# The input projection of a hybrid mLSTM and attention layer: weights in 512-column units over a ring of nine slices, and mLSTM's two output gates multiplied in the projection

## What was changed

- WCOL goes from 256 to 512: 19 units, nine of them token units in which 512 columns move. Unit 0 keeps matmuls of 272 and 256 columns: each token tile is two parts in two banks.
- From unit 1 on the loops are turned round. A unit has two halves of six banks; in each, "step" k does the three matmuls of slice k for all six banks, and then goes on to k + 1. All six banks of a half are full within its last step.
- `w_hi` and `w_lo` are a ring of nine slices in place of two slots of eight. Slice k of a unit may be written when the second half of the unit before is through slice k - 1 (`slice_free`). `raw` holds two pairs of slices, loaded by a DMA for each pair (four for a unit).
- The high part of unit 0 is made by ACT, not POOL.
- A tick stays about one group; in unit 0 a tile takes a whole tick, not a half.
- Order of units: silu(z) comes last. In its two units DVE multiplies each evacuated bank by sigmoid(o), loaded back from `p_tok` ("load o", "gate product"), and the product is stored where silu(z) was. mlstm loads this one tensor, and its product "gate" goes.

```diff
-WCOL = 256
+WCOL = 512
+SPAN = 12
+STEP = SPAN / 2 / KT
+SLICES = 9
...
-        tick = t / 2
-        at("sp", tick - (4.5 if t < 3 else 2.9), "load x", t)
...
+        at("sp", t - (8.0 if t < 3 else 3.9), "load x", t)
+        at("act", t - 2.9, "square", t)
...
+        at("pe", t - 0.6, "transpose", t)
+        at("act", t - 0.55, "act high", t)
+        at("dve", t - 0.5, "act low", t)
+        at("pe", t, "first unit", t)
...
+    for u in range(1, len(projection_units())):
+        start = SPAN * u
         for k in range(KT):
+            ready = start - (5.9 if u > 1 else 0.0) + STEP * k if k else start - 6.2
+            if k % 2 == 0:
+                at("sp", ready - (2.2 if u > 1 or k else 2.0), "load weights", u, k)
+            at("dve", ready, "high", u, k)
+            at("pool", ready + 0.1, "low", u, k)
+            for half in range(2):
+                at("pe", start + SPAN / 2 * half + STEP * k, "step", u, half, k)
+        for half in range(2):
+            for b in range(NB):
+                tick = start + SPAN / 2 * (half + 1) - STEP + STEP / NB * (b + 1) + 0.1
+                at("act", tick, "evacuate", u, half, b)
...
+                    at("dve", tick + 0.15, "gate product", u, half, b)
+                if b % NCH == NCH - 1:
+                    at("act", tick + 0.3, "send", u, 2 * half + b // NCH)
...
                     elif kind == "load weights":
...
+                        pair = (KT * u + k) // 2
+                        if pair >= 2:
+                            sp.wait_ge(lo_made, CREDIT + 2 * (pair - 1))
+                        sp.dma_start(raw[:, pair % 2, :, 0:width(u)], w_cols[:, k:k + 2, col:col + width(u)])\
+                            .then_inc(raw_loaded[pair % 2], 16)
...
+                    elif kind == "gate product":
+                        u, half, b = n
+                        i = quarters_before(u) + 2 * half + b // NCH
+                        dve.wait_ge(o_loaded[i % 2], CREDIT + 16 * (i // 2 + 1))
+                        dve.wait_ge(evacuated[b], CREDIT + uses_before(u, half) + 1)
+                        where = stage[:, b // NCH, b % NCH, :]
+                        nc.vector.tensor_mul(where, where, o_in[i % 2][:, b % NCH, :]).then_inc(oz_made, 1)
...
+                    elif kind == "step":
+                        u, half, k = n
+                        i = ring(u, k)
+                        if half == 0:
+                            pe.wait_ge(lo_made, CREDIT + KT * u + k + 1)
+                        for b in range(NB):
+                            if k == 0:
+                                pe.wait_ge(evacuated[b], CREDIT + uses_before(u, half))
...
-                    elif kind == "gate":
-                        u = n[0]
-                        dve.wait_ge(o_loaded[u % 2], CREDIT + 16 * (u // 2 + 1))
-                        dve.wait_ge(z_loaded, CREDIT + 16 * (u + 1))
-                        nc.vector.tensor_mul(gate_o[u % 2][:], gate_o[u % 2][:], gate_z[:]).then_inc(oz_made, 1)
```

More of the change, by code:

```diff
@@ L159, in project_plan @@
-    units = projection_units()
-    at("sp", -4.45, "load weights", 0)
-    for k in range(KT):
[L162 to L166, removed]
-        for k in range(KT):
[L168 to L172, removed]
@@ new lines, in project_plan @@
+        at("act", t - 2.9, "square", t)
+        at("dve", t - 2.7, "mean", t)
+        at("act", t - 2.6, "root", t)
+        at("dve", t - 2.5, "norm", t)
+        at("pe", t - 0.6, "transpose", t)
+        at("act", t - 0.55, "act high", t)
+        at("dve", t - 0.5, "act low", t)
+        at("pe", t, "first unit", t)
+        at("act", t + 1.1, "first out", t)
+    for k in range(KT):
+        if k % 2 == 0:
+            at("sp", (-7.9, -6.9, -2.8, -2.7)[k // 2], "load weights", 0, k)
+        at("act", (-3.0, -3.0, -2.2, -2.2, -1.7, -1.7, -1.6, -1.6)[k] + 0.01 * k, "first high", k)
+        at("pool", -2.5 + 0.1 * k, "low", 0, k)
@@ L181, in project_plan @@
         at(engine, tick, kind)
-    at("sp", 20.3, "load gains")
-    at("pool", 22.0, "swap gains")
+    at("sp", 26.3, "load gains")
+    at("pool", 28.0, "swap gains")
     for t in range(TT):
-        base = ROPE_AT + ROPE_STEP * t
+        base = ROPE_AT + SPAN * t
         for engine, tick, kind in (
[L187 to L190, removed]
+                ("sp", 0.3, "load tile"), ("dve", 1.5, "tables"), ("act", 1.6, "rope square"), ("dve", 2.0, "sum squares"),
+                ("act", 2.4, "rope root"), ("dve", 2.5, "cosine"), ("pool", 2.5, "sine"), ("dve", 2.9, "invert"),
+                ("dve", 3.6, "add"), ("pool", 4.0, "rope normalise"), ("act", 4.7, "rope high"), ("dve", 5.4, "rope low"),
+                ("sp", 6.3, "store v")):
@@ L207, in project @@
         NU_P = len(units)
+        o_unit = next(unit for unit in units if unit[0] and unit[3] == S_OM)
         act_hi, act_lo = sc.sb("act_hi", [P, KT, T], F32R), sc.sb("act_lo", [P, KT, T], F32R)
[L209 to L212, removed]
+        w_hi = sc.sb("w_hi", [P, SLICES, NIF + WCOL], F32R)
+        w_lo = sc.sb("w_lo", [P, SLICES, NIF + WCOL], F32R)
+        raw = sc.sb("raw", [P, 2, 2, NIF + WCOL])
+        stage = sc.sb("stage", [P, 2, NCH, CH])
         ident = sc.sb("ident", [P, P])
@@ L395, in _ @@
                 for _, _, kind, n in plan["pool"]:
[L396 to L400, removed]
+                    if kind == "low":
                         u, k = n
@@ L677, in _ @@
[L677 to L682 removed]
+                        u, half, b = n
+                        s = b // NCH
```

252 lines of the change are left out of this document (135 added, 117 removed).

## The computation

```python
h = _rmsnorm(x, norm_pre)
p = h @ w_in                                    # (tokens, 9744 columns)
q_m, k_m, v_m, o_m, z_m, if_raw, q_a, k_a, v_a, z_a, g_m, g_a = split(p)
...
h_mem = (h_f + h_b)                             # mLSTM, forward and backward
y_m = (h_mem * sigmoid(o_m) * silu(z_m)) @ w_mo
...
y_a = (att * silu(z_a)) @ w_ao                  # attention with 2-D rotary q_a, k_a
merged = sigmoid(g_m) * y_m + sigmoid(g_a) * y_a
return x + merged @ w_out                       # and a last rmsnorm
```

## The kernel as it stood

| | before |
|---|---|
| median of 3 runs | 2586.27 us |
| profiled execution: own time / span | 2584.93 us / 2583.1 us |
| project | 0 to about 1358 us |
| attend | about 1358 to 1885 us |
| mlstm | about 1885 to 2160 us |
| finish | about 2160 to 2583 us |
| PE busy | 2427.8 us, 94% |
| DVE, ACT, POOL busy | 43%, 35%, 32% |

### Profiler output for the unedited kernel

How to read it: one execution, slowest core, us unless ns; L and a number is a source line. 1 busy time by engine, 2 the same in 40 slices (tenths; PEclk the granted TensorE clock), 3 DMA queues, 4 the chain that set the end, 5 groups by cost and what they waited for, 6 DMA issues and landing times. The chain is left out here.

```text
span 2583.1 us, 37333 instructions
## 1 busy us (share of the span) xinstructions
PE 2427.8 (94%) x14357; PEld 2119.0 (82%) x14357; DVE 1099.3 (43%) x1959; ACT 915.0 (35%) x1708; POOL 834.4 (32%) x724
## 2 busy tenths in 40 slices
PE   6999999999999999999997998989869995999998
PEld 6999998888999998888875777777658884888887
DVE  5211222232322233222106888888768883113322
ACT  5111111111211212212116877777767773211121
POOL 2111222132322233212105777767600002533320
PEclk9999999999999999999998999999989997999999
DMA  4322233333333233332214233231055544743332
GB/s 152 99 77 92 83 112 107 123 110 111 100 104 124 95 112 115 115 116 90 86 49 151 88 105 111 80 100 37 15 167 172 176 130 144 257 167 126 118 139 82
DMA packets 203610, 292.96 MB, mean 113 GB/s; under 512 B 9296, under 2 KB 145328, under 8 KB 203440
## 3 DMA queue, kind: packets, MB, share of 16 engines
q1 hardware_dynamic: 169168, 230.41, 27.8%
q10 hardware_dynamic: 34272, 60.31, 6.3%
HBM read 183.53 MB, written 107.15 MB: 113 GB/s over the span
## 5 line engine op out<-in xcount | busy, mean ns | idle before, releaser
L407 POOL TENSOR_TENSOR a_w_lo<-a_raw,a_w_hi 128x256 fp32r<-128x256 f32 (+1 forms) x304 | 242.0, 825 | 881.8 <-DVE a_w_hi L503 881.2
L727 PE MATMUL a_acc<-a_w_hi,a_act_hi 128*128 128x256 f32 (+1 forms) x1728 | 488.5, 283 | 0.7 <-POOL a_w_lo L407 0.7
L728 PE MATMUL a_acc<-a_w_lo,a_act_hi 128*128 128x256 f32 (+1 forms) x1728 | 487.8, 282 | 0.0
L729 PE MATMUL a_acc<-a_w_hi,a_act_lo 128*128 128x256 f32 (+1 forms) x1728 | 487.6, 282 | 0.0
L678 ACT ACTIVATE a_stage<-a_acc 128x512 f32<-128x512 f32 x222 | 132.7, 598 | 821.8 <-PE a_acc L729 821.7
L728 PE MATMUL a_acc<-a_act_lo,a_w_hi 128*128 128x512 f32 x960 | 381.1, 397 | 0.0
L727 PE MATMUL a_acc<-a_act_hi,a_w_hi 128*128 128x512 f32 x960 | 380.6, 396 | 0.0
L729 PE MATMUL a_acc<-a_act_hi,a_w_lo 128*128 128x512 f32 x960 | 376.8, 392 | 0.0
L1487 POOL TENSOR_TENSOR t_prob<-t_prob,t_rsum 128x1024 f32<-128x1024 f32 (+1 forms) x192 | 308.5, 1610 | 123.2 <-DVE t_rsum L1507 123.2
L727 PEld LDWEIGHTS a_acc<-a_w_hi,a_act_hi 128*128 128x128 f32 x1728 | 327.4, 189 | 1.0 <-POOL a_w_lo L407 1.0
L729 PEld LDWEIGHTS a_acc<-a_w_hi,a_act_lo 128*128 128x128 f32 x1728 | 327.8, 190 | 0.0
(11 more groups left out here) (207 smaller groups left out, 3989.3 us busy)
## 6 DMA issues: line engine op xcount, KB each, us to landing
a_raw<-w_in SPq DMA_DIRECT2D x37, 1024.0 KB, 5.1
p_feat<-a_stage ACTq DMA_DIRECT2D x40, 768.0 KB, 3.5
p_tok<-a_stage ACTq DMA_DIRECT2D x36, 768.0 KB, 3.9
stacks<-a_flat SPq DMA_DIRECT2D x72, 256.0 KB, 2.4
t_q<-stacks SPq DMA_DIRECT2D x8, 1536.0 KB, 6.6
t_k<-stacks SPq DMA_DIRECT2D x16, 768.0 KB, 9.2
m_raw<-p_feat SPq DMA_DIRECT2D x24, 512.0 KB, 4.1
f_stage<-p_feat SPq DMA_DIRECT2D x12, 1024.0 KB, 6.9
```

The lines of the kernel that those rows point to most:

```text
L407: nc.gpsimd.tensor_sub(w_lo[cut], raw[:, k, 0:width(u)], w_hi[cut].bitcast(F32)).then_inc(lo_made, 1)
L727: nc.tensor.matmul(out, stat_hi, mov_hi, start=first, stop=False)
L728: nc.tensor.matmul(out, stat_hi, mov_lo, start=False, stop=False)
L729: return nc.tensor.matmul(out, stat_lo, mov_hi, start=False, stop=last)
```

## Forecast, written ahead of the run

From 23.72 us on, project was taken as bound by how fast PE takes matmuls. Terms: -11.5 + 13.6 + 6.1 - 0.75 + 2.5 + 2.3 - 7.2 = +5.1 us, forecast 2590.5 us, range 2576 to 2602.

## Timing with the edit

New time over old: 1.0016, so close to no change.

The changed kernel takes **2590.65 us** (median of 20 runs, 2588.45 to 2593.84), the kernel before 2586.25 us (20 runs, 2584.46 to 2590.21). The ratio is 1.0016, with a 95% interval of 1.0009 to 1.0023: slower by 4.4 us, which lies inside the 0.2% that the prediction called no change. Forecast were 2590.5 us and +5.1 us.

The account below looks back on a forecast made before the run.

Parts of the forecast that it names:

- part 1: Project's token units: sixteen of 256 columns become eight of 512, at 231.7 ns a matmul; -11.5 us.
- part 2: Unit 0: transposes right before their own matmuls leave PE idle 1.24 us for each of tiles 1 to 11; +13.6 us.
- part 3: Start of unit 0: first matmul at 29.8 us, not 23.72, +6.1 us; unit 0's stall goes, -0.75 us.
- part 4: Unit 1: slice 7's copy stands behind "offsets" on DVE, so PE waits; +2.5 us, bounds 0 and 5.
- part 5: End of project: gate product before the send, last two sends share the DMA engines; +2.3 us, bounds 1 and 4.
- part 6: mlstm: without its gate product on DVE, PE's waits for m_xe, m_st_lo and the last gate shrink; -7.2 us.
- The first rival: Project's 512-column matmuls come at 226.7 ns: -23.0 us in token units, net -6.4, 2580 us; chance 0.2.
- The second rival: Clock stays up in mlstm after its waits: up to 8.5 us more gained, net -3.4, 2583 us; chance 0.1.
- The other rivals: Includes turned loops making PE wait at project's changes of half: +11 us, 2601 us; chance 0.18.
- the fourth: Rival: waits at the bursts of banks bring stretches at clock 0.50; seven are +24 us, 2615 us; chance 0.05.

Follow-up runs that it names:

- experiment 3: Changed kernel with the gate chain's DVE step "offsets" moved behind the copy of unit 1's slice 7: 2586.30 us.
- experiment 6: Kernel before, with mlstm's product of the two gates made on one element only, all waits as they were: 2576.78 us.
- experiment 5: Kernel before, with weights of units 1 to 37 at rows of 256 columns in place of 272: 2581.69 us.
- experiment 4: Changed kernel with weight rows of 512 columns in place of 528 from unit 1 on: 2568.54 us.
- experiment 7: Changed kernel with the 512-column rows of experiment 4, each beginning 16 columns (64 bytes) later: 2592.34 us, one execution.
- experiment 8: Changed kernel with rows 576 columns apart in place of 528: 2568.49 us, one execution.
- experiment 9: Changed kernel with rows of 544 columns, each beginning 128 bytes further: 2590.49 us, one execution.
- experiment 1: Changed kernel with the transposes of each tile put ahead of the matmuls of the tile before again: 2578.45 us.
- experiment 2: Changed kernel with tile 0's high part (ACT) and low part (DVE) put ahead of the last four high parts of the weights: 2586.84 us.

## Afterwards

### Why the prediction was right, point by point

The sum, part by part, against the two profiled executions. Part 1 is measured with experiment 3's units 1 to 18, which have no wait in them (1231.8 us, before 1244.5 for the same work).

| step | predicted | measured |
|---|---|---|
| part 1, matmuls of units 1 to 18 | -11.5 | -12.7 |
| part 2, transposes before their matmuls | +13.6 | +15.2 |
| part 3, the start; the stall that goes | +6.1 - 0.75 | +6.85 - 0.75 |
| part 4, slice 7 in unit 1 | +2.5 | +6.1 |
| part 5, the end of project | +2.3 | +1.2 |
| part 6, mlstm's product | -7.2 | -9.5 |
| attend's matmuls (not changed) | 0 | +3.1 |
| the rest | 0 | -0.5 |
| sum | +5.1 | +8.9 |

The 3.1 us of attend are no effect that repeats: from attend's first matmul to mlstm's it is 518.5 us in the profile before and 521.6 here, but 519.0 and 520.3 in experiments 6 and 5, which edit the kernel before, and 518.8 to 521.4 in the eight that edit the changed kernel. Without them the steps add up to +5.8 us, and with the 4.3 us that edit 3 gave by the medians in place of 6.1, to +4.0; the medians say +4.4.

That the forecast came within 1 us of this is in part luck. Six parts were off by 0.75 to 3.6 us, some up and some down, and the errors nearly cancel. What the runs bear out is the list of mechanisms and their signs.

- **Part 1** was right to take 231.7 and not 226.7 ns: token units came at 232.0, which is 10.7 us of the 12.7. The feature units, put at nothing, gave some 2.7 us more (230.7 ns against 231.7, an estimate from the one feature unit that holds no transposes). The reason given for the rate (rows longer by 16 columns than a power of two) was half the truth: experiments 4 and 7 to 9 show it is the rows' beginnings. The first rival needed exactly what experiment 4 does, and got its rate then.
- **Part 2**: eleven times 1.3 us as forecast (1.24), plus 0.8 us that was left out: one more batch of transposes now lies inside unit 0.
- **Part 3**: the chain of landings and copies came as worked out: pair 2 was copied from 21.99 (forecast 22.0), pair 3 from 26.57 (25.8), and that delay is the 0.75 us of the end.
- **Part 4** named the right slice and the right queue. The term was mis-sized: the wait was 3.3 us (forecast 2.5, bounds 0 and 5), because "offsets" was done 1.0 us later than worked out, and no price was put on the clock behind it. The trace of before had shown that a wait of 2.8 us in mlstm can bring a stretch at 0.50; it did so here, for 2.8 us more in this execution and less in most others (experiment 3).
- **Part 5** was put too high. The gate product cost 0.8 us on the way to the send, as estimated (0.7). The other 1.6 of the 2.3 us were for two sends that share the DMA engines, and the prediction doesn't say how they add up; the last send's landing came only 0.1 us later. The remaining 0.3 us lie between attend's first load and its first matmul.
- **Part 6** had the right sum by a wrong split. It took 1.2 us from each wait for m_xe; those waits shrank only from 2.8 to 2.6 us (0.7 in all). What went instead were the three shorter waits for the gate just before it (2.0 us), the three for m_st_lo (2.3) and 1.1 us of the last one for the gate. That makes 6.1 us. The other 3.4 are the clock: one stretch of 6.8 us at 0.50, in which 24 matmuls ran where 47 run now, is gone. The second rival, the clock, had a chance of 0.1 and up to 8.5 us; this much of it came, from one fall of three.
- **The other rivals.** No wait stands at any change of half or of bank, and units 2 and 16 are at granted clock 1.00 throughout. The Trainium skill, TensorE: Matmul & The Clock Gate, "A second HAM failure mode: psum-queue depth-cycling", was the rule behind the fourth. It ties the fall to short idling between groups of matmuls; here there was none, and no fall, so the trace neither confirms it nor speaks against it.

The change was not empty: mlstm's part gives 9.5 to 10 us, and wide matmuls can give far more than they did here. At rows that begin well, two matmuls of 256 columns cost 240.0 ns and one of 512 costs 226.7. Over 2304 pairs that is 30.7 us. At the rows of 272 and 528 columns that the two kernels have, it is 236.6 against 232.0 ns, or 10.7 us. What was gained went into an order of steps (parts 2 to 4), which experiments 1 to 3 bring back in part with a few ticks; the rows' beginnings (experiment 4) are the larger gain.

### What to carry to other kernels

Where the bound is how fast matmuls follow one another, read their rate per unit and compare it with the best stage of the same program: a few ns too many over thousands of matmuls are a finding, and here the cause was where the rows of a tile begin. When a plan is rewritten, look first at what each engine has between a producer and its consumer: a batch of transposes right ahead of its own matmuls leaves the whole chain bare, once for each tile. And price a wait with what the clock may take behind it; here 3.3 us of waiting cost 6.1 in one profile and 4.3 by the medians.

### What the runs showed of the hardware

- A matmul in fp32r with 128 x 128 weights, at granted clock 1.00, started every 226.7 ns at 512 columns and every 120.0 ns at 256 when all rows of weights began at multiples of 256 bytes from where the tile begins. 106.7 ns for 256 columns more is 2.4 GHz exactly, and 13.3 ns stay for each matmul at both widths.
- The Trainium skill, TensorE: Matmul & The Clock Gate, "Back-to-back issue gap", has N / 2.4 + 2.5 ns for an isolated matmul at the full clock, and says that in a stream with weight loads the spacing is another, about 131 ns at N = 512. The N / 2.4 agrees with these rows. The 2.5 ns do not: they show 13.3. Nor does the 131 ns: every matmul here has its weight load, and none of these units came below 226.7.
- With rows of 528 columns, which begin 0, 64, 128 and 192 bytes off in turn, with rows that all begin 64 bytes off and with rows of 544, a matmul that moves 512 columns cost 230.7 to 232.2 ns, whether the weights were the moving or the stationary operand. With 256 moving columns it is the other way round: 118.3 ns at rows of 272 columns, 120.0 at rows of 256. Why it helps one width and hurts the other was not found.
- After PE's wait in unit 1 (2.3 to 3.2 us by the view of waits) the granted clock was 0.50 for 6.8 us in one profile, for 3.4 in four and not at all in two. In mlstm it fell after the first and the third wait of 2.6 us and not after the second, in the changed kernel and in experiment 6 alike, though all three were as long. What tells them apart stays open.
